# A decoder layer on eight cores: weight copies moved behind the mixer's own work, taps ahead of a low part, and x1's low parts one tile late

**Profile.** The page is one execution under the profiler, slowest core; times in us unless marked ns, Lnnn a source line. Parts: engine busy times, 40 slices in busy tenths (PEclk is TensorE's granted clock), DMA queues, the critical chain, the costliest instruction groups (busy, mean ns, idle before and its releaser), DMA issues.

```text
span 302.7 us, 6537 instructions; the slowest of 8 cores (301.2 to 302.7 us)
## 1 busy us (share of the span) xinstructions
PE 285.0 (94%) x2318; PEld 281.2 (93%) x2318; DVE 176.9 (58%) x306; ACT 154.4 (51%) x269; POOL 75.7 (25%) x68
## 2 busy tenths in 40 slices
PE   8899999999999899999999999999999999999930
PEld 7799999899999799999999999999999999999920
DVE  1776999981495936996666766664354354420050
ACT  3869459537581636995655656544435345310010
POOL 2438976899870320000000000000000000000030
PEclk9999999999999999999999999999999999999965
DMA  6999981649879203999576576598666661000016
GB/s 169 281 326 274 335 268 19 136 76 300 201 208 272 64 0 84 235 253 276 182 187 180 168 203 187 150 226 222 183 177 167 209 163 37 2 1 0 2 39 102
DMA packets 31519, 49.68 MB, mean 164 GB/s; under 512 B 3576, under 2 KB 27648, under 8 KB 28800
## 3 DMA queue, kind: packets, MB, share of 16 engines
q1 hardware_dynamic: 31216, 49.01, 59.3%
q10 hardware_dynamic: 272, 0.27, 0.8%
HBM read 48.11 MB, written 1.17 MB: 163 GB/s over the span
## 4 chain that ended last, share of the span: by engine, by line
PE 75%; DVE 9%; issue 6%; ACT 3%; DMA 2%; DVEq 0%; SPq 0%; ACTq 0%
PE banks L910 23%; PE banks L912 23%; PE banks L911 23%; DVE side L628 4%; DMA first_sb<-first 2%; PE banks L1121 2%; PE side L941 1%; PE side L950 1%; ACT v_n L513 1%; PE banks L1125 1%; DVE banks L890 1%; DVE w_lo L640 1%; ACT xg_hi L572 1%; ACT w_hi L468 0%; PE banks L962 0%
## 5 line engine op out<-in xcount | busy, mean ns | idle before, releaser
L910 PE MATMUL banks<-xg_hi,w_hi 128*128 128x260 f32 (+3 forms) x360 | 103.7, 288 | 1.7 <-DVE w_lo L640 1.3
L912 PE MATMUL banks<-xg_hi,w_lo 128*128 128x260 f32 (+3 forms) x360 | 102.9, 286 | 0.0
L911 PE MATMUL banks<-xg_lo,w_hi 128*128 128x260 f32 (+3 forms) x360 | 102.6, 285 | 0.0
L912 PE MATMUL banks<-u_hi,w_lo 128*128 128x260 f32 x256 | 72.3, 283 | 0.0
L910 PE MATMUL banks<-u_hi,w_hi 128*128 128x260 f32 x256 | 72.3, 282 | 0.0
L911 PE MATMUL banks<-u_lo,w_hi 128*128 128x260 f32 x256 | 72.1, 282 | 0.0
L910 PEld LDWEIGHTS banks<-xg_hi,w_hi 128*128 128x128 f32 x360 | 68.2, 189 | 2.9 <-issue 2.9
L911 PEld LDWEIGHTS banks<-xg_lo,w_hi 128*128 128x128 f32 x360 | 68.3, 190 | 0.0
L912 PEld LDWEIGHTS banks<-xg_hi,w_lo 128*128 128x128 f32 x360 | 67.9, 189 | 0.0
L468 ACT ACTIVATE w_hi<-first_sb 128x1024 fp32r<-128x1024 f32 x40 | 42.0, 1054 | 20.6 <-PE banks L912 19.8
L468 ACT ACTIVATE w_hi<-raw 128x1024 fp32r<-128x1024 f32 x40 | 41.9, 1052 | 19.2 <-PE banks L912 19.2
(11 more groups left out here) (159 smaller groups left out, 357.2 us busy)
## 6 DMA issues: line engine op xcount, KB each, us to landing
first_sb<-w SPq DMA_DIRECT2D x20, 1024.0 KB, 7.3
raw<-w SPq DMA_DIRECT2D x19, 1024.0 KB, 6.3
first_sb<-first SPq DMA_DIRECT2D x7, 401.0 KB, 8.7
raw_early<-w SPq DMA_DIRECT2D x2, 1024.0 KB, 12.0
raw<-w SPq DMA_DIRECT2D x2, 512.0 KB, 12.2
y<-xsq SPq DMA_DIRECT2D x2, 260.0 KB, 4.6
first_sb<-first SPq DMA_DIRECT2D x1, 328.0 KB, 3.1
y<-xsq SPq DMA_DIRECT2D x2, 130.0 KB, 6.5
```

The source lines that it names most:

```text
L910: PE.matmul(out, a_hi, b_hi, start=first, stop=False)
L911: PE.matmul(out, a_hi, b_lo, start=False, stop=False)
L912: return PE.matmul(out, a_lo, b_hi, start=False, stop=last)
```

**Old kernel.**

| | before |
|---|---|
| time, median of 3 | 304.45 us (304.15 to 304.6) |
| profiled execution | 304.33 us, span of its slowest core 302.7 us |
| TensorE busy | 285.0 us (94%) |
| VectorE busy | 176.9 us (58%) |
| ScalarE busy | 154.4 us (51%) |
| GpSimd busy | 75.7 us (25%) |
| chain that ended last | PE 75%, DVE 9%, issue 6%, ACT 3%, DMA 2% |

**Reference program.**

```python
h = rms_norm(x, g_mix_pre)
z = h @ w_in
y_a, nb_pool = pool_mixer(z[..., :gw], pool_buf, pos0, w_pool, pool_scale)
y_b, nb_conv = conformer_conv(z[..., gw:3 * gw], conv_buf, conv_w, conv_b, conv_ln_g, conv_ln_b)  # 31 taps, LayerNorm, swish
y_c, v_rows = chunk_spatial_gating(z[..., 3 * gw:5 * gw], sgu_ln_g, sgu_ln_b, sgu_w, sgu_b)      # u * gate
y_d, nb_short = short_gated_conv(z[..., 5 * gw:], short_buf, short_w)
o = jnp.concatenate([y_a, y_b, y_c, y_d], axis=-1) @ w_out
x = x + rms_norm(o, g_mix_post)                                                                  # x1
f = rms_norm(x, g_ffn_pre)
f = jnp.square(jax.nn.relu(f @ w_up)) @ w_down
x = x + rms_norm(f, g_ffn_post)
```

**Patch.** ScalarE writes w_hi 20 and 21 between y_hi 4 and y_hi 5, w_hi 22 after the convolution's root and the load of its Sigmoid table, and w_hi 23 after the last y_hi. VectorE does all remaining taps ahead of y_lo 4, and scales x1's tiles 2 and 3 ahead of the low part of tile 0. TensorE takes the low part of x1's tile k behind the high parts of tile k + 1.

```diff
--- before.py
+++ after.py
@@ -533,31 +533,32 @@
             act.wait_ge(yd_done, T)
             for t in range(T):
                 y_part_hi(6 + t, psum("b", t))
-            hi(20)
             for t in range(T):
                 act.wait_ge(pool_mm, t + 1)
                 SC.activation(y_hi[:, t, :], psum("pool", t)[:, 0:NTK], ACT.Copy, scale=col("pool_scale", t)).then_inc(ya_hi, 1)
+            act.wait_ge(yc_done, 1)
+            y_part_hi(4, psum("u", 0))
+            hi(20)
             hi(21)
-            for t in range(T):
-                act.wait_ge(yc_done, t + 1)
-                y_part_hi(4 + t, psum("u", t))
+            act.wait_ge(yc_done, 2)
+            y_part_hi(5, psum("u", 1))
 
             for t in range(T):
                 act.wait_ge(centre_mm, t + 1)
                 SC.activation(conv_sq[:, t, :], side[t][:, 0:NTK], ACT.Square).then_inc(conv_squared, 1)
             for t in range(T):
                 SC.activation(conv[:, t, :], side[t][:, 0:NTK], ACT.Copy).then_inc(centred, 1)
-            hi(22)
             act.wait_ge(var_mm, T)
             SC.activation(head_root[:, :], side[0][:, VAR:VAR + 2 * NBLK * T], ACT.Sqrt, bias=eps[:, :]).then_inc(conv_root, 1)
             SC.activation(warm_act[:, :], eps[:, :], ACT.Sigmoid)
-            hi(23)
+            hi(22)
             for t in range(T):
                 act.wait_ge(conv_gained, t + 1)
                 SC.activation(side[t][:, 0:NTK], conv[:, t, :], ACT.Sigmoid).then_inc(swish_ready, 1)
             for t in range(T):
                 act.wait_ge(yb_done, t + 1)
                 y_part_hi(2 + t, side[t])
+            hi(23)
             SC.activation(v_root[:, 0:1], eps[:, :], ACT.Sqrt)
 
             for m in range(K):
@@ -776,8 +777,8 @@
                 DVE.scalar_tensor_tensor(out=y_lo[:, t, :], in0=psum("pool", t)[:, 0:NTK], scalar=col("pool_scale", t),
                                          in1=y_hi[:, t, :].bitcast(F32), op0=ALU.mult, op1=ALU.subtract)\
                     .then_inc(y_lo_ready, 1)
+            taps(T * CONV_W)
             y_part_lo(4, psum("u", 0))
-            taps(T * CONV_W)
             u_gated(1)
             y_part_lo(5, psum("u", 1))
 
@@ -835,10 +836,10 @@
             for k in range(2):
                 x1_scale(k, k + 1)
                 x1_add(k, k + 1)
-            for k in range(2):
-                x1_rest(k)
             x1_scale(2, 4)
+            x1_rest(0)
             x1_add(2, 4)
+            x1_rest(1)
             for k in range(4, K, 2):
                 x1_scale(k, k + 2)
                 x1_rest(k - 2)
@@ -1114,18 +1115,23 @@
             for c in range(UP0, UP0 + FIRST_UP):
                 pe.wait_ge(*lo_turn(c))
                 wait_bank(pe, "up", c - UP0)
+            def first_up_lo(k):
+                pe.wait_ge(x1_lo, k + 1)
+                for i in range(FIRST_UP):
+                    last = PE.matmul(psum("up", i)[:, 0:NTK], w_hi[:, (UP0 + i) % NSLOT, k, :], xg_lo[:, k, HC:NX],
+                                     start=False, stop=k == K - 1)
+                    if k == K - 1:
+                        last.then_inc(chunk_done, 1)
+
             for k in range(K):
                 pe.wait_ge(x1_hi, k + 1)
                 for i in range(FIRST_UP):
                     for w in (w_hi, w_lo):
                         PE.matmul(psum("up", i)[:, 0:NTK], w[:, (UP0 + i) % NSLOT, k, :], xg_hi[:, k, HC:NX],
                                   start=k == 0 and w is w_hi, stop=False)
-                pe.wait_ge(x1_lo, k + 1)
-                for i in range(FIRST_UP):
-                    last = PE.matmul(psum("up", i)[:, 0:NTK], w_hi[:, (UP0 + i) % NSLOT, k, :], xg_lo[:, k, HC:NX],
-                                     start=False, stop=k == K - 1)
-                    if k == K - 1:
-                        last.then_inc(chunk_done, 1)
+                if k > 0:
+                    first_up_lo(k - 1)
+            first_up_lo(K - 1)
             for i in range(FIRST_UP, FF):
                 pe.wait_ge(*lo_turn(UP0 + i))
                 wait_bank(pe, "up", i)
```

**After the run.** The kernel needs nearly the same time, 0.44% less.

The changed kernel takes 302.83 us (median of nine runs, 302.5 to 303.73); the kernel before, in nine runs, 304.15 us (303.7 to 304.96). The ratio is 0.9956, with a 95% interval of 0.9941 to 0.9971: 1.3 us faster, between 0.9 and 1.8. The middle of the forecast, 303.6 us, and its whole range, 303.15 to 304.15 us, lie above the measured median. In some executions some of the cores show a lower mean granted clock (0.89, and 0.98 on the others, with the taps alone); these are left out of the ratios, and as only such executions came out for the taps alone, that kernel is read from its six other cores and its time is not judged.

The account below looks back on a forecast made before the run. TensorE, 94% busy, was taken to bound the kernel, so only its idle time could be won: 0.46 + 0.44 = 0.90 us, taken as 0.85. Predicted 303.6 us, range 303.15 to 304.15.

Parts of the forecast that it names:

- The centring matmul of the convolution begins 0.46 us earlier.: Convolution's centring matmul, waiting at 67.87 us for VectorE's last tap: taps going first end the wait, counted as 0.46 us.
- The scaling of x1's tiles 2 and 3 comes 0.8 us earlier and, less 0.36 us of low parts still to do, this gives 0.44.: TensorE's wait for x1's tile 2 at 102.98 us: earlier VectorE scaling, less TensorE's remaining low-part matmuls, wins about 0.44 us.
- Of 0.90 us I take 0.85, as some of the first may not carry through.: Sum of the convolution and x1 waits, 0.90 us, cut to 0.85 because some of the convolution's gain might be lost.
- The delayed w_hi 20 to 23: Output projection's weights: w_lo 23 still in time; risk that ScalarE's first square slips 1.06 us, ending at 305.5 us.
- The range, 303.15 to 304.15.: Whole kernel's time in us, around a predicted 303.6; chance of faster by over 0.2% 0.70, slower 0.05.

**Why the prediction was wrong in size and right in direction.**

The main cause of the gain is that two waits of TensorE shrank or went, on all eight cores: from the first out-projection matmul to that projection's mean square it needs 25.94 us, not 26.48, and from the first x1 matmul to the mean square of x1 10.68, not 11.17: together 1.03 us of the 1.3 measured. With the edits of x1 alone (VectorE's and TensorE's) the kernel came to 0.9975 of the time before, with those of the mixers alone (ScalarE's order and the taps) to 0.9982 (each 0.002 either way), and their product, 0.9957, agrees with the change's 0.9956. The forecast had both waits, but its sum, 0.85 us, was too small: each wait gave more than it was priced at, a discount was taken that nothing showed, and the waits of other cores than the one read were left out.

- *The centring matmul of the convolution begins 0.46 us earlier.* Right: the distance to it fell from 1.92 to 1.45 us, and the stage up to the mean square by 0.54. The reason given, that the taps on VectorE no longer stand behind y_lo 4 (the low part of a mixer output, which waited for ScalarE), is one of two: with the taps alone moved the distance was 1.45 us on the cores with timely weights, and with ScalarE's order alone also, as y_hi 4 is then ready and y_lo 4 costs the taps no wait.
- *The scaling of x1's tiles 2 and 3 comes 0.8 us earlier and, less 0.36 us of low parts still to do, this gives 0.44.* Right: against the first x1 matmul, tile 2 comes at 2.69 us, not 3.49; the stage gave 0.49.
- *Of 0.90 us I take 0.85, as some of the first may not carry through.* This step failed. From the mean square of x1 to TensorE's last mean square every core of both kernels takes 177.21 or 177.22 us: all that is won ahead of it is carried to there. The two waits gave 1.03 us, so the sum should not have been cut. (One core of the changed kernel lost 0.9 us on the way, between the out projection and x1, at a granted clock of 0.50; the kernel with the mixer part alone lost 1.7 us there on one core, also at 0.50.)
- *The delayed w_hi 20 to 23 (high parts of the output projection's weights, copied by ScalarE) were weighed only as risks.* The risks were read rightly: GpSimd waits 1.23 us for w_hi 23 and TensorE waits for nothing there, and ScalarE's first square of the output projection still waits 0.43 us for TensorE. But a term of gain was left out: this is the other part of the step that failed. The sum was read from one core, whose weights landed in time. On two of the eight cores before, ScalarE stood in w_hi 20 or 22 for a transfer, ahead of the mixer's own work, so long that TensorE waited too (3.52 us on core 6, 3.63 on core 3), and the stage took 27.65 and 27.85 us, 1.2 and 1.4 more than on the others; with the x1 part alone, which keeps ScalarE's order, it was five cores. In the profile of the changed kernel no core shows it, but there the first of these transfers landed earlier. With the mixer part alone both were as late on one core, and its stage took 25.92 us. With the first made later still, the kernel before took 3.5 us more (ratio 1.0116), and a core that began w_hi 20 with the first out-projection matmul needed 6.00 us to the centring matmul; under the changed order two cores that began it 0.1 and 0.3 us behind that matmul needed 1.45. (That last kernel came to 1.0021 of the time before and not to the change's 0.9956; its slowest cores lost time by a stop of TensorE, of which the last section tells.)

  So the wait of a late core is real and reaches the time; averaged over the cores of the profile before, the stage shrank by 0.86 us and that of x1 by 0.49, 1.35 in all. That it is the whole of the difference between 1.03 and 1.3 us is not shown: the interval, 0.9 to 1.8, holds both, and the rest of the kernel moved by more than this. In the two profiles TensorE's last mean square begins only 0.99 us earlier on the mean of the cores, and the stretch from it to the end is 0.51 us shorter, which no edit explains; on the slowest core, 4 in both, nearly all of the difference lies in that stretch (14.8 and 13.2 us).
- *The range, 303.15 to 304.15.* It started from a kernel before of 304.45 us (three runs); in nine runs that took 304.15. The measured median lies 0.77 us under the 303.6 of the forecast: 0.30 are this, and 0.47 the sum that was too small, 1.32 measured against 0.85.

What stays open: ScalarE's order alone gave every core the same shorter stage as the whole mixer part, and yet no shorter time (ratio 1.0001, 0.9982 to 1.0020, beside 0.9982, 0.9962 to 1.0003). The intervals overlap, but the mean of the cores' spans shows no gain either: 301.16 us against 301.15, while the whole mixer part, on another chip, brought it from 302.10 to 301.39. In its profile the stretch behind TensorE's last mean square is longer (13.9 us on the mean of the cores, 13.4 before); whether that is why, and whether it is chance, was not tried. So that the shorter stages reach the time whole is shown for x1 and, less firmly, for the mixer part, and not for ScalarE's order by itself.

**What to carry to other kernels.**

Before pricing a reorder on an engine, read the stretch on every core, not on the slowest alone: a copy that waits for a transfer costs the work behind it in order, and only on cores where the transfer happens to be late. Put short steps which a critical engine waits for ahead of copies whose consumer is far off; here ScalarE could then wait 2.1 us for a transfer and the matmul in question began no later. A gain ahead of a long stretch in which one engine does not wait (177.21 us here) is carried to that stretch's end whole; what becomes of it behind that end (10.5 to 15.1 us here) has to be read apart.

**What the runs showed of the hardware.**

**The end of a core goes with the distance to its neighbour.** From the start of TensorE's last mean square to the end of a core there are the same instructions everywhere, and it took 10.5 to 15.1 us. Over seven profiles (28 pairs of cores 0 and 1, 2 and 3, and so on), it was 14.2 us on the mean where both of a pair began it within 0.5 us of each other, each counted from its own first instruction (nine pairs), and 12.7 us where they were 1 us or more apart (14 pairs); the correlation of the distance with the mean of the pair's two times is -0.9, and -0.3 if each core is paired with its other neighbour. On core 0 it is mostly the last transfer of the output that differs (its DMA issues from 290 us on, in the changed kernel, its neighbour 2.5 us away; the last number is us to landing):

```profile
y<-xsq ACTq DMA_DIRECT2D x1, 260.0 KB, 4.4
```

The same row of core 0 with ScalarE's order alone changed, its neighbour 0.2 us away:

```profile
y<-xsq ACTq DMA_DIRECT2D x1, 260.0 KB, 7.4
```

The Trainium skill, HBM Reference, Specifications (TRN2), says that the two cores of a pair share their memory's bandwidth; the traces agree in so far as the times go with the distance to the pair's other core (-0.9) and hardly with that to another (-0.3). That sharing is the cause was not tested, nor whether a change that evens the cores loses by it: in the profile of the changed kernel the pairs began 1.5 to 2.5 us apart, before the change 0.2 to 1.5.

**TensorE can stop where the program has no wait.** With the transfer made later in the changed kernel, TensorE stood still on cores 3 to 7 for 0.2 to 2.3 us (on core 1 for less), each time ahead of the same instruction, the 20th of a group of 24 matmuls, where the program has no wait. The one packet of the instruction queue near that place came from 74.8 us on cores 6 and 7, which stopped longest, and from 72.0 on core 0, which did not stop; the weight transfers kept the DMA engines busy to shares of 0.9 and more in these stretches. On the cores that stopped, TensorE went on 1.1 to 1.5 us after that packet was through. On the cores that did not stop, in all eight profiles, it was through 1.5 us or more ahead of that instruction. Its row among the DMA queues of core 7 from 74 to 75 us (packets, MB, share of the engines):

```profile
q8 instruction: 1, 0.02, 8.2%
```

That TensorE waited for its own instructions fits all of this; that they came late because of the weights was not isolated. The Trainium skill, Runtime: NRT & Kernel Launch, Instruction fetch mechanics, says that an engine's sequencer fetches its instructions by a DMA queue of its own in blocks of 16 KiB; the packet's 0.02 MB agrees within its rounding. After the stop of core 7 the granted clock was 0.57 to 0.58 for 4 us, the lower of TensorE's two levels (1.2 and 2.4 GHz) for most of it; 1.77 us of the stage's loss are left for this.
